# Another hand-written order of blocks in the attention core of a streaming encoder trunk

## The chip, the core and the metric

The kernel runs on one core of one Trainium2 chip, in one launch. The metric is device time in microseconds. A run of it is timed three times; one more execution is profiled, and all rows below come from that one.

## What is computed

Two layers of an encoder trunk run over 640 tokens: 512 of a new stream (the prompt) and 8 running streams of 16 tokens (the samples). Everything is in float32. Layer 1 mixes its tokens by stick-breaking attention with 16 heads of 64; each running stream also attends to 1024 cached keys and values. The part that the change concerns is this (cut):

```python
def sb_core(q, k, v, q_pos, k_pos):
    z = einsum('bqhd,bkhd->bhqk', q, k) * SB_SCALE
    mask = k_pos[None, :] < q_pos[:, None]
    log_keep = where(mask, log_sigmoid(-z), 0.0)
    after = lax.cumsum(log_keep, axis=3, reverse=True) - log_keep
    w = where(mask, exp(log_sigmoid(z) + after), 0.0)
    return einsum('bhqk,bkhd->bqhd', w, v)
```

The rest (pooling mixer, four gated feed-forward halves, norms, embeddings, the projections of values and outputs) is not touched.

## The kernel before

The program is written by hand for each engine: a list of instructions in program order for TensorE, ScalarE, VectorE, POOL and SP, tied by counting semaphores. An engine does its list in order, so a wait holds all that is behind it. Nothing is reordered by a scheduler.

The attention core works on 8 pairs of heads. A pair `i` has ten units `u` (UNITS): six "p" units (two heads `h`, and three parts of the keys, since a head's prompt scores do not fit one PSUM bank) and four "s" units (a block `su` of cached keys of four streams). `g = 10 i + u` numbers them all. Four PSUM banks hold the scores of unit `g` (`g % 4`), bank 4 and 5 gather the outputs, banks 6 and 7 serve in turn all other products, called events. A unit goes through these steps:

- `scores` (TensorE): the product of q and keys, for both heads of a p unit at once. It may write a bank when the weights of the unit four before have been taken from it (`wt_done`).
- `neg_abs` (VectorE) copies minus the absolute value of the scores, `exp_ln` (ScalarE) makes softplus of it in two passes. For p units `softplus` (VectorE) adds the positive part, and `suffix` (TensorE) adds the sums over later keys into the bank by a triangular matrix. For s units `sample_sums` (VectorE) runs a scan and a subtraction, `sample_rows` (ScalarE) an exp, and `suffix` is a transpose of the rows back into the bank.
- `weights` (ScalarE) takes the bank to SBUF (three buffers `wt`), and `values` (TensorE) multiplies it with the values.

The events of a pair are the projections of the next pair's q and k in two parts each (`project`: `qA`, `qB`, `kA`, `kB`, 24 matmuls each), the transposes of the cached keys (`cached_keys`, `kT su j`: four for each block, two on each bank, and `kc_t` must be filled before that block's scores), `tot` (the sums over a stream's own keys, which wait for the copies `own_sp` that VectorE makes behind the softplus of unit 1), `past` (`transpose_past`) and the new k as tokens (`keys_to_tokens`: `kt4`, `kt1`). Event number `k` uses bank `6 + k % 2` and waits until event `k - 2` has been copied out, half of the events by ScalarE and half by VectorE (`evacuate_event`). STEP_EVENTS says which events belong to unit `u`.

The order before is a loop over the units, the same on each engine: at unit `u` TensorE does the scores of `u`, the key turns of STEP_EVENTS, the sums (`suffix`) of unit `u - 2`, the values of unit `u - 4`, and then projections. ScalarE does exp and ln of `u`, the copies, and the weights of `u - 2`; VectorE the copies, `neg_abs` of `u + 1` and the softplus or sums of `u`. `save` steps of the last pair stand at units 2 and 4, weight conversions (`cvt_to`, ScalarE and VectorE, 1024 columns each) at units 1 and 6; in the last pair splits of the outputs (`split_o`) and the conversion of the output weights stand there too. Behind the loop `out_early` does most of the output projection for four token tiles.

SP issues the loads in order: for sample block `n` the keys of block `n + 1` (they wait for the turn of block `n - 1`, since there are two buffers), then the values of block `n` (they wait for the values product of block `n - 2`), then a weight unit at blocks 0 and 2 of a pair. A block's keys and its values are 1 MB each in four DMAs, a weight unit 0.5 MB.

Of the kernel before, what the change touches and what calls it, by code (L numbers as in the profile page):

```python
# [5 lines left out]
P = 128  # L6
# [18 lines left out]
TILES = TOKENS // P  # L25
PROMPT_TILES = SEQ // P
# [3 lines left out]
PAIRS = HEADS // 2  # L30
# [6 lines left out]
ACT = mybir.ActivationFunctionType  # L37
# [21 lines left out]


STEP_EVENTS = {
    0: [("kT", 0, 0), ("kT", 0, 1)],
    1: [("kT", 0, 2), ("kT", 0, 3)],
    2: [("tot",), ("qA",)],
    3: [("kT", 1, 0), ("kT", 1, 1)],
    4: [("kT", 1, 2), ("kT", 1, 3)],
    5: [("past",), ("qB",)],
    6: [("kT", 2, 0), ("kT", 2, 1)],
    7: [("kT", 2, 2), ("kT", 2, 3), ("kA",)],
    8: [("kT", 3, 0), ("kT", 3, 1), ("kB",), ("kT", 3, 2), ("kT", 3, 3)],  # L70
    9: [("kt4",), ("kt1",)],
}
OF_NEXT = ("qA", "qB", "kA", "kB", "kt4", "kt1")
ON_ACT = ("qA", "kA", "kB", "kt4")
# [7 lines left out]
def events_of(i, u):  # L82

    out = []
    for event in STEP_EVENTS.get(u, []):
        owner = i + 1 if event[0] in OF_NEXT else i - 1 if event[0] == "past" else i
        if 0 <= owner < PAIRS:
            out.append((owner, event))
    return out


def number_events():

    order = [(0, (name,)) for name in OF_NEXT]
# [93 lines left out]
def streaming_trunk(nc, x_prompt, x_sample, cache_k, cache_v, state_pool, p_prompt, p_sample, ln_g, ln_b, ffn_w1,  # L188
# [12 lines left out]
    with ExitStack() as ctx:  # L201
# [85 lines left out]
        o_t = v_tok  # L287
# [208 lines left out]
        def attend(pe, split_of, feature_major, out_early):  # L496
# [54 lines left out]
            def event(i, key):  # L551

                {"q": project, "k": cached_keys if key[0] == "kT" else keys_to_tokens if key[0][1] == "t" else project,
                 "t": own_totals, "p": transpose_past}[key[0][0]](i, key)

            def scores(i, u):

                g = NU * i + u
# [82 lines left out]
                ins.then_inc(pv_done, 2)  # L641

            pe.wait_ge(v_done, 2 * TILES)
            for name in OF_NEXT:
                event(0, (name,))
            for i in range(PAIRS + 1):
                for u in range(NU if i < PAIRS else 5):
                    events = events_of(i, u)
                    if i < PAIRS and not (u and u - 1 in TWO_HEADS_AT):
                        scores(i, u)  # L650
                    late = [e for e in events if e[1][0] != "kT"]
                    if u != 8:
                        for owner, key in events:
                            if key[0] == "kT":
                                event(owner, key)
                    else:
                        for owner, key in events[0:2]:
                            event(owner, key)
                    behind = (i, u - 2) if u >= 2 else (i - 1, u - 2 + NU)
                    if 0 <= behind[0] < PAIRS:  # L660
                        suffix(*behind)
                    if u == 2 and i < PAIRS:
                        event(i, ("tot",))
                    behind = (i, u - 4) if u >= 4 else (i - 1, u - 4 + NU)
                    if 0 <= behind[0] < PAIRS and behind[1] not in TWO_HEADS_AT:
                        values(*behind)
                    for owner, key in late:
                        if key[0] != "tot":
                            event(owner, key)
                    if u == 8:  # L670
                        for owner, key in events[-2:]:
                            if key[0] == "kT" and i < PAIRS:
                                event(owner, key)
                    if i == PAIRS and u < 4:
                        out_early(u)
            event(PAIRS - 1, ("past",))

        block = ctx.enter_context(nc.Block())

# [226 lines left out]
        def _(se):  # L906
# [73 lines left out]
            def attend_act():  # L980
                def exp_ln(g):

                    n = cols_of(g % NU)
                    e = e_buf[:, g % 2, 0:n]
                    se.wait_ge(na_done, g + 1)
                    se.activation(e, e, ACT.Exp).then_inc(el_done, 1)  # L986
                    se.wait_ge(el_done, 2 * g + 1)
                    se.activation(e, e, ACT.Ln, bias=1.0).then_inc(el_done, 1)

                def sample_rows(i, u):  # L990

# [19 lines left out]
                for name in OF_NEXT:  # L1011
                    evacuate_event((0, (name,)))
                for i in range(PAIRS + 1):
                    for u in range(NU if i < PAIRS else 5):
                        g = NU * i + u
                        if i < PAIRS:
                            exp_ln(g)
                        for key in events_of(i, u):
                            evacuate_event(key)
                        before = (i, u - 1) if u else (i - 1, NU - 1)  # L1020
                        if 0 <= before[0] < PAIRS and UNITS[before[1]][0] == "s":
                            sample_rows(*before)
                        if 2 <= g < NU * PAIRS + 2:
                            weights(g - 2)
                        if u == 2 and i:

                            if i == 1:
                                se.wait_ge(v_stored, 32 * TILES)
                            se.wait_ge(pv_done, NU * (i - 1) + 8)
                            se.activation(o_t[:, i - 1, 0:PROMPT_TILES, :].rearrange("p t n -> p (t n)"), ps[:, 4, :],  # L1030
                                          ACT.Copy).then_inc(ot_act, 1)
                        if u == 4 and i:
                            se.wait_ge(pv_done, NU * i)
                            se.activation(o_past[:, :, :], ps[:, 5, P:3 * P].rearrange("p (g n) -> p g n", g=2), ACT.Copy)
                            se.activation(o_t[:, i - 1, PROMPT_TILES, :], ps[:, 5, 0:P], ACT.Copy).then_inc(past_saved, 1)
                        if i < PAIRS - 1 and u == 1:
                            cvt_to(first_qk + 2 * i + 4)
                        if i < PAIRS - 2 and u == 6:
                            cvt_to(first_qk + 2 * i + 5)
                        if i == PAIRS - 1 and u in (1, 2, 3):  # L1040
                            split_o(2 * u - 2)
                            split_o(2 * u - 1)
                        if i == PAIRS - 1 and u == 6:
                            split_o(6)
                            cvt_to(first_out + 3)
                        if i == PAIRS and u == 0:
                            cvt_to(first_out + 4)
                split_o(PAIRS - 1)

            for st in stages:  # L1050
# [101 lines left out]
        def _(ve):  # L1152
# [121 lines left out]
            def attend_dve():  # L1274
# [57 lines left out]
                for name in OF_NEXT:  # L1332
                    evacuate_event((0, (name,)))
                neg_abs(0)
                for i in range(PAIRS):
                    for u in range(NU):
                        g = NU * i + u
                        for key in events_of(i, u):
                            evacuate_event(key)
                        if g + 1 < NU * PAIRS:  # L1340
                            neg_abs(g + 1)
                        if UNITS[u][0] == "p":
                            softplus(i, u)
                        else:
                            sample_sums(i, u)
                        if i < PAIRS - 1 and u == 1:
                            cvt_to(first_qk + 2 * i + 4)
                        if i < PAIRS - 2 and u == 6:
                            cvt_to(first_qk + 2 * i + 5)
                        if i == PAIRS - 1 and u in (1, 2, 3):  # L1350
                            split_o(2 * u - 2)
                            split_o(2 * u - 1)
                        if i == PAIRS - 1 and u == 6:
                            split_o(6)
                            cvt_to(first_out + 3)
# [403 lines left out]
```

## Time and profile before

| | before |
|---|---|
| median of 3 runs (lowest to highest) | 2782.53 us (2782.09 to 2782.71) |
| profiled execution | 2782.01 us, its span 2780.3 us |
| TensorE busy | 2597.4 us, 93% of the span |
| VectorE, ScalarE, POOL busy | 1104.5, 846.9, 77.3 us |
| granted clock of TensorE, mean | 0.977 of 2.4 GHz |
| DMA | 259.07 MB, 93 GB/s in the mean |

The span runs from the first to the last instruction; the 1.7 us beside it belong to the launch. Busy times add up what an engine's instructions took, and matmuls overlap, so a sum of matmul times can pass the time that they cover. Where a row names a releaser, it is the instruction whose end freed the one that waited.

### The profile page before, as it was taken

To read this page: it belongs to the slowest core of one execution; us is meant where nothing else is said; L and a number is where in the kernel's file an instruction comes from. 1 tells how busy PE (TensorE), PEld (TensorE's weight loads), DVE (VectorE), ACT (ScalarE), POOL (GpSimd) and SP (SyncE) were. 2 spreads that over 40 slices of the span, in tenths; PEclk is the share of its full clock that TensorE was granted. 3 is DMA by queue.
4 is the path that set the end of the run, shared out by engine and by line. 5 is a ranking of instruction groups with operands and counts; after the bars stand their busy time and mean duration, and the time that the engine had idled before them with its cause. 6 is when DMAs were issued, how large, how long until landed. Compare 5 with 4: busy or idle time off the path is not lost.

```text
span 2780.3 us, 37476 instructions
## 1 busy us (share of the span) xinstructions
PE 2597.4 (93%) x16164; PEld 2314.0 (83%) x16164; DVE 1104.5 (40%) x1529; ACT 846.9 (30%) x1263; POOL 77.3 (3%) x169
## 2 busy tenths in 40 slices
PE   7999999799999998999999997888887899999997
PEld 7998998699899977998899785656654799899976
DVE  3323334633223266432232515445445633233265
ACT  3212221332122133422222324444444322122133
POOL 3000000100000000000000010000000000000000
PEclk9999999799999999999999999999998999999998
DMA  5213221332222122322222144665556232232120
GB/s 159 76 58 97 74 73 42 93 99 73 72 76 76 57 87 61 99 76 63 82 76 72 59 135 124 177 174 164 157 143 188 76 92 68 68 91 76 54 99 38
DMA packets 376612, 259.07 MB, mean 93 GB/s; under 512 B 10433, under 2 KB 339137, under 8 KB 376448
## 3 DMA queue, kind: packets, MB, share of 16 engines
q1 hardware_dynamic: 371344, 239.64, 29.4%
q0 software_dynamic: 5104, 17.04, 1.9%
q8 instruction: 128, 2.10, 0.3%
q14 instruction: 36, 0.29, 0.0%
HBM read 248.22 MB, written 8.42 MB: 92 GB/s over the span
## 4 chain that ended last, share of the span: by engine, by line
PE 82%; DVE 9%; ACT 4%; DMA 2%; issue 2%; SPq 0%; ACTq 0%; DVEq 0%
PE ps L1494 75%; PE ps L498 5%; DVE ring L1174 1%; DMA raw<-in_ffn_w_dram 1%; PE ps L530 1%; ACT ring L924 1%; DVE x L1223 1%; DVE x L1224 1%; DVE stats L1184 1%; ACT x L937 1%; DVE s_sum L1320 1%; DVE xt_lo L1234 1%; PE ps L1551 1%; ACT wt L1003 1%; DVE kc_t L1249 0%
## 5 line engine op out<-in xcount | busy, mean ns | idle before, releaser
L1494 PE MATMUL ps<-xt_hi,ring 128*128 128x384 f32 (+1 forms) x6144 | 1354.1, 311 | 36.8 <-DVE xt_lo L1234 16.2
L1494 PEld LDWEIGHTS ps<-xt_hi,ring 128*128 128x128 f32 x6144 | 1043.6, 191 | 47.1 <-DVE ring L1174 22.1
L1494 PE MATMUL ps<-xt_lo,ring 128*128 128x256 f32 (+1 forms) x3072 | 953.5, 310 | 0.0
L1494 PEld LDWEIGHTS ps<-xt_lo,ring 128*128 128x128 f32 x3072 | 587.0, 191 | 0.2
L1494 PE MATMUL ps<-ring,h_hi 128*128 128x512 f32 x1760 | 549.0, 391 | 0.0
L924 ACT ACTIVATE ring<-raw 128x1024 fp32r<-128x1024 f32 x326 | 324.9, 1028 | 443.6 <-PE ps L1494 350.7
L1174 DVE TENSOR_TENSOR ring<-raw,ring 128x1024 fp32r<-128x1024 f32 x326 | 381.9, 1199 | 161.8 <-ACT ring L924 157.3
L1494 PEld LDWEIGHTS ps<-ring,h_hi 128*128 128x128 f32 x1760 | 332.1, 189 | 68.8
L1377 DVE SCALAR_TENSOR_TENSOR act<-act,ps 128x384 f32<-128x384 f32 (+1 forms) x176 | 85.8, 488 | 687.3 <-PE ps L1494 687.3
L1494 PE MATMUL ps<-ring,h_lo 128*128 128x512 f32 x880 | 343.8, 391 | 0.0
L1072 ACT ACTIVATE h_hi<-act 128x384 fp32r<-128x384 f32 (+1 forms) x176 | 82.8, 471 | 646.4 <-DVE act L1377 646.4
L1494 PE MATMUL ps<-ring,xt_hi 128*128 128x512 f32 (+1 forms) x720 | 229.0, 392 | 23.1 <-DVE ring L1174 16.8
L1494 PEld LDWEIGHTS ps<-ring,h_lo 128*128 128x128 f32 x880 | 166.1, 189 | 33.8
L1494 PEld LDWEIGHTS ps<-ring,xt_hi 128*128 128x128 f32 x720 | 138.1, 196 | 54.4 <-DVE ring L1174 14.3
L1066 ACT ACTIVATE act<-ps 128x384 f32<-128x384 f32 (+1 forms) x176 | 77.0, 437 | 253.4 <-PE ps L1494 251.4
L1494 PE MATMUL ps<-ring,xt_lo 128*128 128x512 f32 (+1 forms) x360 | 139.6, 388 | 0.0
L1383 DVE TENSOR_TENSOR h_lo<-act,h_hi 128x384 fp32r<-128x384 f32 (+1 forms) x176 | 86.6, 492 | 92.1 <-ACT h_hi L1072 92.1
L1281 DVE TENSOR_SCALAR e_buf<-ps 128x512 int32<-128x512 int32 (+1 forms) x80 | 53.0, 662 | 160.0 <-PE ps L498 160.0
L1209 DVE SCALAR_TENSOR_TENSOR x<-x,ps 128x512 f32<-128x512 f32 x50 | 34.2, 685 | 185.6 <-PE ps L1494 185.6
L530 PE MATMUL ps<-ident,k_raw 128*128 128x128 f32 x512 | 74.8, 285 | 15.7 <-ACT kc_t L970 10.6
L530 PEld LDWEIGHTS ps<-ident,k_raw 128*128 128x128 f32 x512 | 57.7, 145 | 33.4 <-issue 30.7
L986 ACT ACTIVATE e_buf<-e_buf 128x512 f32<-128x512 f32 (+1 forms) x80 | 48.6, 608 | 111.4 <-DVE e_buf L1281 110.8
(130 smaller groups left out, 1550.6 us busy)
## 6 DMA issues: line engine op xcount, KB each, us to landing
raw<-in_ffn_w_dram SPq DMA_DIRECT2D x256, 512.0 KB, 4.1
k_raw<-in_cache_k_dram SPq DMA_DIRECT2D x128, 256.0 KB, 5.4
v_raw<-in_cache_v_dram SPq DMA_DIRECT2D x128, 256.0 KB, 3.9
raw<-in_sb_w_in_dram SPq DMA_DIRECT2D x24, 512.0 KB, 6.1
raw<-in_ple_w_gate_dram SPq DMA_DIRECT2D x16, 512.0 KB, 4.1
g_b<-in_ln_g_dram POOLq DMA_DIRECT2D x8, 512.0 KB, 3.9
b_b<-in_ln_b_dram POOLq DMA_DIRECT2D x8, 512.0 KB, 5.2
raw<-in_ffn_w_dram SPq DMA_DIRECT2D x16, 256.0 KB, 3.6
```

The costliest lines, as they stand in the source:

```text
L498: return pe.matmul(out, w, xx, start=start, stop=True, skip_group_check=True)
L530: ins = pe.transpose(ps[:, bank, kb * P:(kb + 1) * P], k_raw[:, sample % 2, j, kb, :], ident[:])
L924: se.activation(ring[:, slot_of(u), 0, 0:cols_in(u)], raw[:, raw_slot(u), 0:cols_in(u)], ACT.Copy).then_inc(w_hi_done, 1)
L986: se.activation(e, e, ACT.Exp).then_inc(el_done, 1)
L1066: se.activation(act[:, PART[p]], ps[:, 2 * ((n - 1) % 2), 0:PART[p].stop - PART[p].start], ACT.Silu).then_inc(act_done, 1)
L1072: se.activation(h_hi[:, i, PART[p]], act[:, PART[p]], ACT.Copy).then_inc(h_hi_done, 1)
L1174: ve.tensor_tensor(ring[:, slot_of(u), 1, 0:n], raw[:, raw_slot(u), 0:n], ring[:, slot_of(u), 0, 0:n].bitcast(F32), ALU.subtract).then_inc ...
L1209: ve.scalar_tensor_tensor(dst, dst, ALPHA, ps[:, n % 4, :], ALU.mult, ALU.add).then_inc(x_upd, 1)
L1281: ve.tensor_scalar(e_buf[:, g % 2, 0:n].bitcast(I32), ps[:, g % 4, 0:n].bitcast(I32), SIGN, None, ALU.bitwise_or).then_inc(na_done, 1)
L1377: ve.scalar_tensor_tensor(act[:, PART[p]], act[:, PART[p]], 0.5, ps[:, 2 * ((n - 1) % 2) + 1, 0:PART[p].stop - PART[p].start], ALU.mult, A ...
L1383: ve.tensor_tensor(h_lo[:, i, PART[p]], act[:, PART[p]], h_hi[:, i, PART[p]].bitcast(F32), ALU.subtract).then_inc(h_lo_done, 1)
L1494: return pe.matmul(out, w, xx, start=first, stop=last, skip_group_check=True)
```

## The change

The loop over units goes, and each engine gets its order written out for a pair. Sizes, buffers, banks and the waits of each step stay; STEP_EVENTS is changed so that the events are numbered in the new order, which sets who shares a bank with whom. The first key turn of block 0 moves to the end of the pair before, ahead of `kt4` and `kt1`. The diff, cut (SP and POOL have no edit of their own):

```diff
 STEP_EVENTS = {
-    0: [("kT", 0, 0), ("kT", 0, 1)],
-    1: [("kT", 0, 2), ("kT", 0, 3)],
-    2: [("tot",), ("qA",)],
...
+    0: [("kT", 0, 2), ("kT", 0, 3)],
+    1: [("qA",)],
+    2: [("kT", 1, 0), ("kT", 1, 1), ("tot",)],
+    3: [("kT", 1, 2), ("kT", 1, 3)],
+    4: [("qB",)],
+    5: [("kT", 2, 0), ("kT", 2, 1), ("past",)],
+    6: [("kT", 2, 2), ("kT", 2, 3)],
+    7: [("kA",)],
     8: [("kT", 3, 0), ("kT", 3, 1), ("kB",), ("kT", 3, 2), ("kT", 3, 3)],
-    9: [("kt4",), ("kt1",)],
+    9: [("kT", 0, 0), ("kT", 0, 1), ("kt4",), ("kt1",)],
 }
```

TensorE:

```diff
+            for i in range(PAIRS):
+                follows = i + 1 < PAIRS
+                scores(i, 0)
+                turn_keys(i, 0, 1)
+                if i:
+                    suffix(i - 1, 8)
+                    values(i - 1, 7)
+                    suffix(i - 1, 9)
+                if follows:
+                    project(i + 1, ("qA",))
+
+                scores(i, 2)
+                suffix(i, 0)
+                turn_keys(i, 1, 0)
+                if i:
+                    values(i - 1, 8)
+                own_totals(i, ("tot",))
+
+                scores(i, 3)
+                turn_keys(i, 1, 1)
+                suffix(i, 1)
+                if i:
+                    values(i - 1, 9)
+
+                suffix(i, 2)
+                values(i, 1)
+                if follows:
+                    project(i + 1, ("qB",))
+
+                scores(i, 5)
+                suffix(i, 3)
+                turn_keys(i, 2, 0)
+                if i:
+                    transpose_past(i - 1, ("past",))
+
+                scores(i, 6)
+                turn_keys(i, 2, 1)
+                suffix(i, 4)
+                values(i, 2)
+
+                suffix(i, 5)
+                values(i, 4)
+                if follows:
+                    project(i + 1, ("kA",))
+
+                scores(i, 8)
+                turn_keys(i, 3, 0)
+                suffix(i, 6)
+                if follows:
+                    project(i + 1, ("kB",))
+                turn_keys(i, 3, 1)
+
+                suffix(i, 7)
+                scores(i, 9)
+                if follows:
+                    turn_keys(i + 1, 0, 0)
+                values(i, 5)
+                if follows:
+                    keys_to_tokens(i + 1, ("kt4",))
+                    keys_to_tokens(i + 1, ("kt1",))
+
+            last = PAIRS - 1
+            suffix(last, 8)
+            values(last, 7)
+            out_early(0)
+            suffix(last, 9)
```

ScalarE, from the middle of a pair:

```diff
+                    exp_ln(g + 5)
+                    weights(g + 3)
+                    turned(i, 2, 0)
+                    if i < PAIRS - 2:
+                        cvt_to(first_qk + 2 * i + 5)
...
+                    exp_ln(g + 6)
+                    sample_rows(i, 5)
+                    turned(i, 2, 1)
+                    weights(g + 4)
...
+                    weights(g + 7)
+                    exp_ln(g + 9)
+                    sample_rows(i, 8)
+                    if follows:
+                        turned(i + 1, 0, 0)
+                        evacuate_event((i + 1, ("kt4",)))
```

VectorE, likewise:

```diff
+                    neg_abs(g + 5)
+                    turned(i, 2, 0)
+                    if i:
+                        evacuate_event((i - 1, ("past",)))
+                    sample_sums(i, 5)
+                    if i < PAIRS - 2:
+                        cvt_to(first_qk + 2 * i + 5)
...
+                    neg_abs(g + 6)
+                    neg_abs(g + 7)
+                    turned(i, 2, 1)
+                    softplus(i, 6)
+                    softplus(i, 7)
+                    if last:
+                        for c in range(2, 6):
+                            split_o(c)
+                        cvt_to(first_out + 3)
+
+                    neg_abs(g + 8)
+                    turned(i, 3, 0)
+                    sample_sums(i, 8)
```

In the built program the start of a pair stood so on TensorE before (the scores of both heads are the products of `q_t` and `k_t` with their mask, `k_raw` rows are key turns, `relu_s` rows the sums of sample units, `wt,v_tok` the values of a p unit, `one,own_sp` the own sums):

```order
L521 MATMUL ps<-ident,k_t_84 128x128 x5
L498 MATMUL ps<-q_t_83,k_t_84 128x128 x4
L498 MATMUL ps<-q_t_83,k_t_84 128x256 x2
L498 MATMUL ps<-mask_r,ident_r 128x384 x2
L530 MATMUL ps<-ident,k_raw 128x128 x8
L609 MATMUL ps<-ident,relu_s 128x128 x4
L530 MATMUL ps<-ident,k_raw 128x128 x8
L609 MATMUL ps<-ident,relu_s 128x128 x4
L498 MATMUL ps<-wt,v_tok 64x512 x2
L498 MATMUL ps<-kc_t,q_blk_74 32x512 x4
L498 MATMUL ps<-sp_p,neg_tri 128x512
L498 MATMUL ps<-sp_p,neg_ones 128x128
```

and stands so now, with one key turn ahead of the values of sample unit 5 and the tokens of k, one behind the scores, and the first rows of the next q's projection (`xt_hi`, `ring`) ahead of the first sample scores:

```order
L531 MATMUL ps<-ident,k_raw 128x128 x8
L499 MATMUL ps<-v_raw,wt 32x128 x16
L522 MATMUL ps<-ident,k_t_84 128x128 x5
L499 MATMUL ps<-q_t_83,k_t_84 128x128 x4
L499 MATMUL ps<-q_t_83,k_t_84 128x256 x2
L499 MATMUL ps<-mask_r,ident_r 128x384 x2
L531 MATMUL ps<-ident,k_raw 128x128 x8
L605 MATMUL ps<-ident,relu_s 128x128 x4
L499 MATMUL ps<-wt,v_tok 64x512 x2
L605 MATMUL ps<-ident,relu_s 128x128 x4
L1649 MATMUL ps<-xt_hi,ring 128x384
L1649 MATMUL ps<-xt_lo,ring 128x384
```

The two key turns that stood behind the scores are thus parted, and the sample scores that stood right behind the values have the projection ahead of them.

On VectorE the stretch from the copies of the next q to the softplus of unit 7 was, before (`e_buf` rows are `neg_abs`, `kc_t` rows key copies, `sp_p` softplus, `s_sum` and the `relu_s` behind it the sample sums, `v_tok` the adds of the past output):

```order
L1256 TENSOR_SCALAR act<-ps 128x256
L1263 COPY q_blk<-act 64x8x16 x2
L1281 TENSOR_SCALAR e_buf<-ps 128x512
L1320 SCALAR_TENSOR_TENSOR s_sum<-e_buf,s_sum,relu_s 128x512
L1323 TENSOR_TENSOR relu_s<-ps,s_sum 128x512
L1249 COPY kc_t<-ps 128x512
L1281 TENSOR_SCALAR e_buf<-ps 128x512
L1297 SCALAR_TENSOR_TENSOR sp_p<-ps,e_buf 128x512
L1174 TENSOR_TENSOR ring<-raw,ring 128x1024
L1249 COPY kc_t<-ps 128x512
L1281 TENSOR_SCALAR e_buf<-ps 128x512
```

and is now:

```order
L1400 TENSOR_SCALAR relu_s<-ps 128x512
L1362 COPY kc_t<-ps 128x512
L1385 TENSOR_TENSOR v_tok<-v_tok,ps 64x128 x2
L1433 SCALAR_TENSOR_TENSOR s_sum<-e_buf,s_sum,relu_s 128x512
L1436 TENSOR_TENSOR relu_s<-ps,s_sum 128x512
L1287 TENSOR_TENSOR ring<-raw,ring 128x1024
L1394 TENSOR_SCALAR e_buf<-ps 128x512 x2
L1362 COPY kc_t<-ps 128x512
L1410 SCALAR_TENSOR_TENSOR sp_p<-ps,e_buf 128x512 x2
```

The copy of the scores of unit 6 (`e_buf`) stood ahead of the scan of block 1; now the scan, its subtraction and the weight split stand ahead of it, and the copies of units 6 and 7 follow each other.

## Rows read from the trace of the kernel before

**Rows 1.** Windows: length, busy (instructions) of each engine, PEclk, DMA, GB/s.

```profile
1666.99:1725.22 58.23, 46.98 (x353) 33.54 (x352) 27.23 (x44) 25.91 (x46) 4.35 (x7) 0.97 0.39 110
1725.22:2082.05 356.83, 299.35 (x2575) 211.74 (x2575) 173.97 (x281) 167.09 (x305) 22.17 (x37) 0.99 0.58 163
2082.05:2168.05 86.00, 65.19 (x490) 42.95 (x490) 39.01 (x57) 37.12 (x65) 5.39 (x10) 0.90 0.54 161
```

**Rows 2.** Waits of TensorE, pairs 1 to 6: total us, times, longest.

```profile
PE ps L498 <- ACT wt L1003: 17.9, 13, 1.6
PE ps L1494 <- ACT kc_t L970: 11.3, 6, 2.0
```

**Rows 3.** Timeline of TensorE, pair 2: start us, us, instructions [idle before].

```profile
1875.93 1.13 PE L498 MATMUL ps<-act,k_t 64*128 64x512 f32 x4
...
1877.27 1.06 PE L530 MATMUL ps<-ident,k_raw 128*128 128x128 f32 x8
1878.16 0.81 PE L498 MATMUL ps<-sp_p,neg_tri 128*128 128x384 f32 x2
...
1879.33 1.08 PE L498 MATMUL ps<-v_raw,wt 128*32 128x128 f32 x32
1880.35 1.23 PE L530 MATMUL ps<-ident,k_raw 128*128 128x128 f32 x8
...
1884.00 0.41 PE L1494 MATMUL ps<-xt_hi,ring 128*128 128x384 f32 x1 [1.99 <-ACT kc_t L970]
...
1895.63 1.36 PE L530 MATMUL ps<-ident,k_raw 128*128 128x128 f32 x8
```

**Rows 4.** Groups by form, 1670 to 2150: busy us, mean ns, idle before.

```profile
L1281 DVE TENSOR_SCALAR e_buf<-ps 128x512 int32<-128x512 int32 x63 | 43.4, 689 | 110.5 <-PE ps L498 110.5
...
L986 ACT ACTIVATE e_buf<-e_buf 128x512 f32<-128x512 f32 x64 | 40.2, 629 | 99.2 <-DVE e_buf L1281 98.6
...
L970 ACT ACTIVATE kc_t<-ps 128x512 f32<-128x512 f32 x64 | 37.2, 581 | 3.9 <-PE ps L530 3.5
...
L1323 DVE TENSOR_TENSOR relu_s<-ps,s_sum 128x512 f32<-128x512 f32 x32 | 22.1, 692 | 1.1
...
L1174 DVE TENSOR_TENSOR ring<-raw,ring 128x1024 fp32r<-128x1024 f32 x17 | 20.6, 1222 | 8.5 <-ACT ring L924 8.4
L1320 DVE TENSOR_TENSOR_SCAN s_sum<-e_buf,s_sum,relu_s 128x512 f32<-128x512 f32 x16 | 20.5, 1280 | 0.4
...
L994 ACT ACTIVATE relu_s<-relu_s 128x512 f32<-128x512 f32 x32 | 20.1, 628 | 7.9 <-DVE relu_s L1323 6.9
...
L1272 DVE TENSOR_TENSOR v_tok<-v_tok,ps 64x128 f32<-64x128 f32 x14 | 4.0, 286 | 6.4 <-PE ps L548 6.2
```

**Rows 5.** SP's timeline, landing of four key loads, TensorE's wait in pair 7.

```profile
1857.31 2.02 SPq L725 DMA_DIRECT2D v_raw<-in_cache_v_dram  x4
...
L715 SPq DMA_DIRECT2D k_raw<-in_cache_k_dram x4: 703/950/1422, 1859.9 to 1863.4; - x4
...
DMA to landing us min/median/max: 5.3/5.5/6.1
...
2094.41 2.10 SPq L725 DMA_DIRECT2D v_raw<-in_cache_v_dram  x4
...
2111.09 1.97 PE L530 MATMUL ps<-ident,k_raw 128*128 128x128 f32 x8 [2.28 <-DMA k_raw<-in_cache_k_dram]
```

**Rows 6.** The chain of waits, two k projections: start us, us, what.

```profile
1823.36 5.99 PE ps L1494 x24
...
1884.00 4.40 PE ps L1494 x24
```

**Rows 7.** Timeline of TensorE at the end of the attention core.

```profile
2131.83 1.08 PE L498 MATMUL ps<-v_raw,wt 128*32 128x128 f32 x32
...
2143.99 0.77 PE L1494 MATMUL ps<-ring,xt_hi 128*128 128x512 f32 x1 [5.05 <-DVE ring L1174]
...
2168.05 0.50 PE L1494 MATMUL ps<-ring,xt_hi 128*128 128x512 f32 x1 [2.38 <-DVE xt_lo L1329]
```

More of the change, by code:

```diff
@@ L85, in events_of @@
     for event in STEP_EVENTS.get(u, []):
-        owner = i + 1 if event[0] in OF_NEXT else i - 1 if event[0] == "past" else i
+        ahead = event[0] in OF_NEXT or u == 9
+        owner = i + 1 if ahead else i - 1 if event[0] == "past" else i
         if 0 <= owner < PAIRS:
@@ L92, in number_events @@
 def number_events():
-    order = [(0, (name,)) for name in OF_NEXT]
+    order = [(0, event) for event in [("qA",), ("qB",), ("kA",), ("kB",)] + STEP_EVENTS[9]]
     for i in range(PAIRS + 1):
@@ L643, in attend @@
             pe.wait_ge(v_done, 2 * TILES)
[L644 to L675, printed above, removed]
@@ L676, in attend, with turn_keys @@
-            event(PAIRS - 1, ("past",))
+            def turn_keys(i, su, half):
+                for j in (2 * half, 2 * half + 1):
+                    cached_keys(i, ("kT", su, j))
+            for name in OF_NEXT[0:4]:
+                project(0, (name,))
+            turn_keys(0, 0, 0)
+            keys_to_tokens(0, ("kt4",))
+            keys_to_tokens(0, ("kt1",))
+            for i in range(PAIRS):
[50 more added lines that the diff above has]
+                    keys_to_tokens(i + 1, ("kt1",))
@@ L678, in streaming_trunk @@
+            last = PAIRS - 1
[3 more added lines that the diff above has]
+            suffix(last, 9)
+            values(last, 8)
+            out_early(1)
+            values(last, 9)
+            out_early(2)
+            transpose_past(last, ("past",))
+            out_early(3)
         block = ctx.enter_context(nc.Block())
@@ new lines, in turned, with save_prompt, save_samples @@
+                def turned(i, su, half):
+                    evacuate_event((i, ("kT", su, 2 * half)))
+                def save_prompt(i):
+                    if i == 0:
+                        se.wait_ge(v_stored, 32 * TILES)
+                    se.wait_ge(pv_done, NU * i + 8)
+                    se.activation(o_t[:, i, 0:PROMPT_TILES, :].rearrange("p t n -> p (t n)"), ps[:, 4, :],
+                                  ACT.Copy).then_inc(ot_act, 1)
+                def save_samples(i):
+                    se.wait_ge(pv_done, NU * (i + 1))
+                    se.activation(o_past[:, :, :], ps[:, 5, P:3 * P].rearrange("p (g n) -> p g n", g=2), ACT.Copy)
+                    se.activation(o_t[:, i, PROMPT_TILES, :], ps[:, 5, 0:P], ACT.Copy).then_inc(past_saved, 1)
@@ new lines, in attend_act @@
+                for name in OF_NEXT[0:4]:
+                    evacuate_event((0, (name,)))
+                turned(0, 0, 0)
+                evacuate_event((0, ("kt4",)))
+                for i in range(PAIRS):
+                    g = NU * i
+                    follows = i + 1 < PAIRS
+                    last = not follows
+                    exp_ln(g)
+                    if i:
+                        sample_rows(i - 1, 9)
+                    turned(i, 0, 1)
+                    if i:
+                        weights(g - 2)
+                    exp_ln(g + 1)
+                    if i:
+                        weights(g - 1)
+                    if follows:
+                        cvt_to(first_qk + 2 * i + 4)
+                    if follows:
+                        evacuate_event((i + 1, ("qA",)))
+                    if i:
+                        save_prompt(i - 1)
+                    exp_ln(g + 2)
+                    weights(g)
+                    turned(i, 1, 0)
+                    exp_ln(g + 3)
+                    sample_rows(i, 2)
+                    turned(i, 1, 1)
+                    weights(g + 1)
+                    if i:
+                        save_samples(i - 1)
+                    exp_ln(g + 4)
+                    weights(g + 2)
+                    if follows:
+                        evacuate_event((i + 1, ("qB",)))
+                    exp_ln(g + 5)
[4 more added lines that the diff above has]
+                    if last:
+                        split_o(0)
+                        split_o(1)
+                    exp_ln(g + 6)
+                    sample_rows(i, 5)
+                    turned(i, 2, 1)
+                    weights(g + 4)
+                    if last:
+                        split_o(2)
+                        split_o(3)
+                    exp_ln(g + 7)
+                    weights(g + 5)
+                    if follows:
+                        evacuate_event((i + 1, ("kA",)))
+                    if last:
+                        split_o(4)
+                        split_o(5)
+                        cvt_to(first_out + 3)
+                    exp_ln(g + 8)
+                    turned(i, 3, 0)
+                    weights(g + 6)
+                    if follows:
+                        evacuate_event((i + 1, ("kB",)))
+                    if last:
+                        split_o(6)
+                    turned(i, 3, 1)
+                    weights(g + 7)
+                    exp_ln(g + 9)
+                    sample_rows(i, 8)
+                    if follows:
+                        turned(i + 1, 0, 0)
+                        evacuate_event((i + 1, ("kt4",)))
@@ L1048, in attend_act @@
+                cvt_to(first_out + 4)
+                weights(NU * PAIRS - 2)
+                save_prompt(PAIRS - 1)
+                sample_rows(PAIRS - 1, 9)
+                weights(NU * PAIRS - 1)
+                save_samples(PAIRS - 1)
                 split_o(PAIRS - 1)
```

108 lines of the change are left out of this document (42 added, 66 removed).

## The prediction

> **What bounds the kernel now.** I cut the span into stretches first. The change touches only the attention core, from the first scores at 1667 us to the output projection at 2168 us, so three windows hold all that can move [rows 1]: pair 0 with 58.23 us, pairs 1 to 6 with 356.83 us (59.47 a pair), pair 7 with its tail with 86.0 us. In the middle window TensorE is busy 299.35 us, 49.9 a pair, VectorE 174 and ScalarE 167 us. TensorE is the bound, but it stands for 57.5 us, 9.6 a pair. The list of who waited for whom, next, names the releasers: not one DMA, but short evacuations and weights of ScalarE, each at one fixed place of a pair [rows 2]. The timeline shows such a place [rows 3]: the k projection of the next pair starts 1.99 us late, behind a key copy. The copy itself takes 0.58 us; it is late because ScalarE, in order, did weights, a weight conversion and an exp and ln first. So a pair's length is TensorE's work plus the waits that three hand-written orders cause.
>
> **What the change removes, adds and moves.** No instruction is added or taken out on any engine; each has its old size, and every buffer and bank is the old one. ScalarE's functions stay those of one table. So the work on TensorE, VectorE, ScalarE, POOL and SP is as before, and only waits can change. I first reduce a pair to pure work. Of the 49.9 us busy, 0.65 are two stretches at half clock in six pairs (1.6 us in a projection [rows 6], a little beside it), and 0.75 are stops inside key turns, whose two halves wait for two banks: 1.23 and 1.36 us in two of them against 1.06 undisturbed, with a third like them [rows 3]. Work is 48.5 us; what stands beside it at full clock is 9.6 + 0.75 = 10.3 us.
>
> Then I walk the new order of one pair, engine by engine, each step at the mean of its row [rows 4]; the overlap of queued neighbours and the tenth of a microsecond at a change of engine about cancel. Four places remain where TensorE must wait.
>
> - The sums of sample block 1. VectorE now does, in this order, the two adds of the past output (0.57), the scan (1.28) and its subtraction (0.69), a weight split (1.22), and the first copy of scores 6 (0.69); ScalarE then exp and ln (1.26) and the exp of sample block 1 (0.63). That is 6.35 us after the past output is turned. TensorE has scores, a key turn, sums and values to do meanwhile, which take 4.42 us by the same four blocks in the trace (1875.93 to 1880.35 [rows 3]). Wait: 1.9 to 2.0 us.
> - The turn of the new k into tokens needs the bank that ScalarE empties after the last sample's exp, ln, the exp of block 2 and one key copy: 0.69 + 1.26 + 0.63 + 0.58 = 3.16 us after the scores. A key turn and sample values (0.89 + 1.02) cover 1.9. Wait: 1.3 us.
> - The past output's turn needs the bank of the first key turn of block 2, emptied behind exp, ln and one weight pass: 3.0 us against sums and a turn, 1.2 + 0.9. Wait: 0.9 us.
> - Before the first values of a pair the saves of the last pair's outputs must be done: scan, subtraction, exp, key copy, weights and two small saves, near 4.8 us, against a turn, two sums and values, 3.6. Wait: 1.2 us.
>
> Five more of 0.1 to 0.35 us make 1.1. Sum 6.5 us instead of 10.3. The old waits are gone because the next pair's projections (up to 4.4 us each) now stand where exp, ln and key copies run: the first part of q behind the sums that are left of the last pair, the first part of k behind the second values of the two heads.
>
> **Pairs 1 to 6:** 6 x (10.3 - 6.5) = 22.8 us less. **Pair 0** has no sums or values of a pair before it: 48.5 - 4.4 = 44.1 us of work; the walk leaves 7 us of waits, and a key turn done ahead of it costs 0.6. With its old stretch at half clock (2 us) 53.8 instead of 58.2: 4.4 less. **Pair 7** has no projections to hide anything. It reaches the key turn of block 2 about 3 us sooner, but must wait for those keys, and then ScalarE and VectorE convert three output weights (3 x 1.22 on VectorE [rows 4]) ahead of block 2's exp, which makes the last key turn wait some 4.5 us: 1 us more in all. From the values of block 1 (2131.83) to the projection (2168.05) the trace has 36.2 us, with a wait of 5.05 for the fourth output weight [rows 7]. That weight is loaded behind the same values, so its wait stays at 3.7; but the sums and values of two units now run before it, and the last split is covered by the fourth early projection: 3.5 less. Together 2.5 less.
>
> Sum: 22.8 + 4.4 + 2.5 = 29.7 us off the profiled execution's 2782.0, half a microsecond under the median of the runs shown (2782.53): **2752 us**.
>
> **Queues that it is moved past.** SP is in order: the values of block 0 are loaded when the last pair's block 2 values are done, then a weight unit, then keys of block 2. From the first issue (1857.31) the last of those keys starts at 1863.4 and lands 5.3 to 6.1 us later: 11.4 to 12.2 us [rows 5]. Before, both parts of the q projection stood between those values and that key turn; now the larger part stands ahead of both, and the way between is 11.3 us of work and 1.2 of waits, 12.5. I price a miss at nothing, with 0.3 to 1.1 us in hand; without that hand every pair pays the difference. The next key loads, queued behind values of block 1, have two more in hand. POOL's sums of later blocks end some 10 us before they are read.
>
> **The clock.** The k projection of one pair took 5.99 us where it takes 4.40, both 24 matmuls [rows 6]; it ran at 1.2 GHz, half the clock, behind a wait of some two microseconds, while four of the seven pairs with a like wait kept 2.4 GHz. The sum keeps as many such stretches as before. The Trainium skill, "TensorE: Matmul & The Clock Gate", section "A second HAM failure mode: psum-queue depth-cycling", says that frequent small idles of TensorE between groups, from cycling through PSUM banks, make the clock fall and recover in turn; ten short waits a pair at bank turns are that pattern. The trace agrees only now and then. By that rule each of seven k projections would pay, not three.
>
> **The rivals.**
> *Half clock in each pair.* The longest new wait stands just ahead of the k projection, as the old one did. Seven times 1.6 us instead of three: 6.4 us more, 2758. Against it: four pairs escaped. Chance 0.10.
> *The waits come back.* In-order engines may pass each delay on, so that the ring of exp, ln, sums and weights keeps its length: 2777 to 2787. For it: ScalarE and VectorE stand idle half of the time and still are late. Against it: four of the old places have no like in the walk. Chance 0.06.
> *Keys become the bound, slower.* In pair 7 the keys of block 2 came 16.7 us after the values ahead of them (2094.41 to 2111.09) and held TensorE for 2.28 [rows 5]. If every pair's keys needed 17.5 us, because loads now bunch together, each would lose 5 us at that turn: 8 x 5 = 40 against 29.7, so 2792. It decides from 16.2 us on (12.5 + 29.7/8). Against it: pair 7 had three output weights in between, 3.5 MB and not 2.5. Chance 0.07.
> *TensorE alone.* If waits fell to 2 us a pair: 6 x 8.3 + 8 + 4 = 62 off, 2720. The four walks above speak against it. Chance 0.05.
> That the change does not do what it says is excluded by the order of the built program, shown above; only its times are open.
>
> **How the numbers follow.** My forecast has 0.72. Its own bounds: the walk's waits off by a third either way (2.2 us x 7 = 15 us) give 2737 to 2767; with the half-clock rival inside, **2736 to 2768** holds 0.8. A measurement here can tell about 0.2% (5.6 us) from no change. Faster: 0.72 + 0.10 + 0.05 + 0.03 of the returning waits = 0.90. Same: the other 0.03 and 0.01 of the keys. Slower: 0.06 of the keys.
>
> **What would show it.** Right: pairs of 55 to 56 us; TensorE's waits in pairs 1 to 6 near 40 us, with the relu exp of ScalarE and the key copy ahead of the token turn as their main releasers, at 2 and 1.3 us each; no wait on the own sums' copy. Wrong: a DMA among the releasers in every pair (keys), pairs of 59 us with other releasers (waits come back), or k projections of 6 us in most pairs (clock).

## The result, and the profile after

| | before | after |
|---|---|---|
| median (lowest to highest) | 2782.62 us (2782.09 to 2782.82, 4 runs) | 2759.95 us (2754.71 to 2762.83, 4 runs) |
| profiled execution | 2782.01 us | 2757.95 us, its span 2756.2 us |

The ratio is 0.9917, 95% interval 0.99 to 0.9934: faster by 0.8%, 22.7 us. The forecast was 2752 (2736 to 2768). The runs of after spread by 8 us, those of before by 0.7. Of all the runs below two are slow ones, 2944.75 and 5137.22 us, both in the experiment with the q projection, and count in its median of 2782.77 us alone (2782.21 without them).

The windows of after, cut where those of [rows 1] are cut, at the first scores of pairs 0, 1 and 7 and at the end of the last early projection (length, busy of PE, PEld, DVE, ACT, POOL, then PEclk, the mean granted clock of TensorE as a share of 2.4 GHz, DMA share, GB/s):

```profile
1670.56:1724.97 54.41, 46.44 (x353) 33.47 (x352) 29.04 (x45) 24.83 (x45) 3.66 (x6) 0.97 0.42 116
1724.97:2056.43 331.46, 297.20 (x2575) 210.66 (x2574) 178.10 (x282) 165.10 (x305) 23.05 (x36) 0.99 0.63 175
2056.43:2146.06 89.63, 64.95 (x483) 43.09 (x483) 39.16 (x58) 38.45 (x66) 6.07 (x10) 0.85 0.53 157
```

Against [rows 1] each stretch gives:

| stretch | before | after | difference | forecast |
|---|---|---|---|---|
| ahead of the attention core (code unchanged) | | | +2.4 | 0 |
| from the first q projection to the first scores | 15.51 | 16.64 | +1.1 | with pair 0 |
| pair 0 | 58.23 | 54.41 | -3.8 | -4.4 |
| pairs 1 to 6 | 356.83 | 331.46 | -25.4 | -22.8 |
| pair 7 and tail | 86.00 | 89.63 | +3.6 | -2.5 |
| behind it (code unchanged) | | | -2.1 | 0 |
| sum | | | -24.1 | -29.7 |

TensorE's list of waits in pairs 1 to 6 of after (in total, times, longest):

```profile
PE ps L605 <- ACT relu_s L1039: 13.5, 18, 1.9
PE ps L522 <- ACT kc_t L1015: 7.2, 6, 1.2
PE ps L549 <- ACT kc_t L1015: 5.7, 6, 1.0
PE ps L499 <- ACT v_tok L1072: 5.1, 6, 0.8
PE ps L499 <- ACT wt L1048: 1.2, 6, 0.2
```

All releasers of [rows 2] at their old places are gone, and no DMA and no own sums' copy is in the list. It adds up to 32.7 us; the whole list of before, 57.9. The places are those of the walk. TensorE's timeline in pair 2, all its rows with a wait:

```profile
1784.46 0.66 PE L605 MATMUL ps<-ident,relu_s 128*128 128x128 f32 x4 [0.31 <-ACT relu_s L1039]
...
1798.39 0.66 PE L605 MATMUL ps<-ident,relu_s 128*128 128x128 f32 x4 [0.24 <-ACT relu_s L1039]
...
1799.89 1.09 PE L499 MATMUL ps<-wt,v_tok 128*64 128x128 f32 x12 [0.85 <-ACT v_tok L1072]
...
1808.12 0.41 PE L549 MATMUL ps<-ident,o_past 128*128 128x128 f32 x2 [0.95 <-ACT kc_t L1015]
...
1814.85 0.66 PE L605 MATMUL ps<-ident,relu_s 128*128 128x128 f32 x4 [1.90 <-ACT relu_s L1039]
1815.71 0.87 PE L499 MATMUL ps<-wt,v_tok 128*64 128x384 f32 x4 [0.21 <-ACT wt L1048]
...
1834.63 0.73 PE L522 MATMUL ps<-ident,k_t 128*128 128x128 f32 x5 [1.20 <-ACT kc_t L1015]
```

Forecast were 1.9 to 2.0 for the sums of block 1 (measured 1.90), 1.3 for the token turn (1.20), 0.9 for the past output (0.95) and 1.2 for the first values (0.85).

In pair 7 the list of waits of after says something else; the rows are its three longest:

```profile
PE ps L531 <- DMA k_raw<-in_cache_k_dram: 8.4, 2, 6.8
PE ps L531 <- ACT kc_t L1015: 7.6, 1, 7.6
PE ps L1649 <- DVE ring L1287: 4.6, 1, 4.6
```

All waits listed there add up to 24.7 us, and to 20.1 us before. VectorE's timeline shows what is ahead of the scores of unit 8 in that pair:

```profile
2097.05 3.02 DVE L1442 TENSOR_TENSOR xt_lo<-v_tok,xt_hi 128x640 fp32r<-128x640 f32 x4
2099.99 3.49 DVE L1287 TENSOR_TENSOR ring<-raw,ring 128x1024 fp32r<-128x1024 f32 x3
2103.40 0.68 DVE L1394 TENSOR_SCALAR e_buf<-ps 128x512 int32<-128x512 int32 x1
```

Four splits of the outputs and three of the output weights, 6.4 us, hold the copy of those scores, on which ScalarE's exp, ln and the key copies behind them wait; the last key turn starts at 2106.03, 7.61 us late.

### The profile page after: what moved, and what is told of

It is laid out like the page before. It is cut to its first block and busy times, and to the rows that moved or that the text cites. A ratio compares the mean times of both kernels' runs of the same rounds, so it can differ in the third digit from the quotient of the medians.

```text
span 2756.2 us, 37476 instructions
## 1 busy us (share of the span) xinstructions
PE 2596.5 (94%) x16164; PEld 2315.2 (84%) x16164; DVE 1108.5 (40%) x1529; ACT 844.1 (31%) x1263; POOL 78.1 (3%) x169
## 3 DMA queue, kind: packets, MB, share of 16 engines
q1 hardware_dynamic: 371344, 239.64, 29.7%
```

## The experiments

All ran on one chip on which the kernel before took 2787.45 and 2788.11 us (medians of the two groups of runs). The **walk** is the theory of the prediction: TensorE's time is its work plus the waits that the three orders leave at named places, and each can be taken away alone. The rival is the **ring**: a delay taken away at one place comes back at another.

**The changed kernel again.**

> The changed kernel once more, as the yardstick of the next three runs and to see what its times spread over. Walk theory (length = TensorE's work + waits that the in-order lists of ScalarE and VectorE cause): near 2758 us, pairs 1 to 6 of 55.2 us, 1.9 us of wait ahead of the sums of sample block 1 in each pair. If the spread of the first times (2754.7 to 2762.8) comes from pair 7, its waits for keys and the time at half clock differ from the first profile (6.8 us, and 7.6 us behind a key copy) while the pairs do not; if it comes from the pairs, their lengths differ.

2757.39 us (2753.45 to 2766.19), ratio 0.9903 (0.9884 to 0.9921). Undisturbed pairs (those with a PEclk of 1.00) are 55.17 to 55.20 us again, but the two pairs at a PEclk of 0.97 are now 1 and 4, where they were 0 and 3, and pair 7 up to the last past turn takes 79.94 us instead of 84.72. Pairs 0 to 6 add up to 385.87 and 386.01 us, so the 4.5 us between the two profiled executions come from pair 7: there the longest wait for keys is 5.7 instead of 6.8 us and that for the fourth output weight 3.3 instead of 4.6, while the one at the last key turn is 7.6 in both. What made the run of 2766.19 us long no profile shows.

**One weight split later.**

```diff
                     sample_sums(i, 5)
-                    if i < PAIRS - 2:
-                        cvt_to(first_qk + 2 * i + 5)
...
                     neg_abs(g + 6)
                     neg_abs(g + 7)
+                    if i < PAIRS - 2:
+                        cvt_to(first_qk + 2 * i + 5)
                     turned(i, 2, 1)
```

> One edit on VectorE: the split of a weight unit (1.2 us) in the middle of a pair goes from ahead of the copies of scores 6 and 7 to behind them (pairs 0 to 5). Walk theory: the longest wait of a pair, 1.9 us ahead of the sums of sample block 1, falls by one split to 0.7 to 0.8 us in six pairs, nothing else grows: 6.8 us faster than the changed kernel, near 2751. Rival (the ring of exp, ln, sums and weights keeps its length, so a wait taken away comes back at the next place): the wait falls, another grows by as much, and the time stays within 1 us of the changed kernel's.

2749.37 us (2741.82 to 2755.33), ratio 0.9862 (0.9841 to 0.9883). Its list of waits in pairs 1 to 6 begins:

```profile
PE ps L605 <- ACT relu_s L1039: 7.9, 18, 0.8
PE ps L522 <- ACT kc_t L1015: 7.2, 6, 1.2
PE ps L549 <- ACT kc_t L1015: 5.4, 6, 1.0
```

The longest wait fell from 1.9 to 0.8, nothing came back in the other rows, and each of pairs 1 to 6 is 54.04 to 54.08 us: 1.1 less, as walked, in pairs 1 to 5, while pair 6, which has no weight split, took 54.04 before and 54.08 now. The windows of pairs 1 and 3 of this kernel, behind them pairs 2 and 3 of after:

```profile
1720.07:1774.11 54.04, 49.25 (x431) 34.77 (x430) 30.08 (x48) 27.69 (x51) 3.69 (x6) 1.00 0.64 182
...
1828.15:1882.23 54.08, 49.30 (x430) 34.90 (x429) 30.09 (x48) 27.69 (x51) 3.70 (x6) 1.00 0.67 182
```

```profile
1780.14:1835.29 55.15, 49.24 (x430) 34.86 (x429) 29.87 (x48) 27.68 (x51) 3.87 (x6) 1.00 0.64 178
1835.29:1892.02 56.73, 50.83 (x431) 36.42 (x430) 29.89 (x48) 27.67 (x51) 3.87 (x6) 0.97 0.62 174
```

All seven pairs have PEclk 1.00 in this profiled execution, the shortest of the four runs (2741.82 us, mean clock 0.981); the others have mean clocks of 0.977 to 0.979, and no profile shows which stretches lowered them. The ring falls here: the median is 8 us under that of the changed kernel, and the intervals do not meet (0.9883 and 0.9884 are their nearest ends).

**Output weights loaded behind the last pair's keys of block 2.**

```diff
                 if sample + 1 < 4 * PAIRS:
                     load_keys(sample + 1)
+                if i == PAIRS - 1 and su == 1:
+                    for key in load_order[raw_at[first_out]:raw_at[first_out] + RAWS]:
+                        load_unit(key)
                 load_values(sample)
...
-                if i == PAIRS - 1 and su == 0:
-                    for key in load_order[raw_at[first_out]:raw_at[first_out] + RAWS]:
-                        load_unit(key)
```

> One edit on SP, last pair only: the first three output weight units (1.5 MB) are loaded behind the keys of sample block 2, not ahead of them. If pair 7 is held by those keys: the wait of 6.8 us for them falls by about 5 (1.5 MB at 290 GB/s) to 1 to 2 us, the half clock behind it goes too, and the time falls by 5 to 8 us. Rival (the keys are not what matters, since the conversions of the output weights on ScalarE and VectorE hold the last key turn anyway): the wait for keys falls, the wait of 7.6 us behind the key copy grows by as much, and the time stays within 1 us.

2758.48 us (2750.84 to 2760.16), ratio 0.9891 (0.9876 to 0.9906): no gain that can be told from the changed kernel. The longest wait for keys falls to 3.2 us, but the wait at the last key turn is still 6.0 and that for the fourth output weight grows to 5.0. So with these three loads moved the wait for keys is about half as long, and that alone gives nothing. Neither forecast holds in full: the time stayed, but the wait at the key turn did not grow, and the experiment before, which left this pair as it was, shows 6.0 there too. That the conversions behind the keys still hold the pair fits the next experiment; it is not shown by this one.

**The last conversions of output weights behind the key copies of block 3.**

```diff
-                        cvt_to(first_out + 3)
...
                     turned(i, 3, 1)
+                    if last:
+                        cvt_to(first_out + 3)
```

(on ScalarE and on VectorE)

> One edit on ScalarE and VectorE, last pair only: the three output weight conversions go from ahead of the exp of unit 8 and the copy of its scores to behind the last key copies. If these conversions hold pair 7: the wait of 7.6 us at the last key turn falls to 4 us or less (three splits of 1.2 us on VectorE less), 3.5 to 5 us faster, with less half clock. Rival (the conversions must be done before the early output projection anyway): the wait moves there and the time stays within 1 us of the changed kernel's.

2755.24 us (2750.04 to 2758.57), ratio 0.9883 (0.9868 to 0.9898). The waits of pair 7:

```profile
PE ps L531 <- DMA k_raw<-in_cache_k_dram: 7.1, 2, 5.6
PE ps L605 <- ACT relu_s L1039: 5.8, 4, 3.8
PE ps L531 <- ACT kc_t L1015: 2.6, 1, 2.6
```

The wait at the last key turn falls from 7.6 to 2.6, that for the fourth weight is gone, and 2 us come back at the sums of block 3 (3.8 instead of 1.8). Pair 7 up to the past turn takes 74.29 us, against 79.94 to 84.72 in the two profiles of the changed kernel. The two medians differ by only 2 us, with overlapping intervals, so the gain is shown in the profile (the shortest of the four runs), not in the time.

**The first part of the next q projection back behind the own sums.**

```diff
-    1: [("qA",)],
-    2: [("kT", 1, 0), ("kT", 1, 1), ("tot",)],
+    2: [("kT", 1, 0), ("kT", 1, 1), ("tot",), ("qA",)],
...
-                if follows:
-                    project(i + 1, ("qA",))
...
                 own_totals(i, ("tot",))
+                if follows:
+                    project(i + 1, ("qA",))
```

(and ScalarE's two copies of it behind those of the own sums)

> One part of the change undone: the first part of the next q's projection stands behind the own sums again, on TensorE and in ScalarE's copies. Walk: the sums over own keys and the key turn ahead of them then wait some 2.7 us in each pair for the copies that the projection hid (against 0.1 in the changed kernel): 2.5 to 3.0 us a pair, 18 to 21 us in seven pairs, so near 2776 us, and TensorE's list of waits shows the new wait at the first sample scores or the own sums. Rival (the place of this projection isn't where the gain comes from; in-order engines give it back elsewhere): within 5 us of the changed kernel.

2782.77 us (2778.77 to 2785.67), ratio 0.9982 (0.9972 to 0.9992): 25 us over the changed kernel, where 18 to 21 were expected, and most of the gain of 30 us that it shows on this chip. The waits new in pair 3 of its timeline:

```profile
1857.45 1.09 PE L530 MATMUL ps<-ident,k_raw 128*128 128x128 f32 x8 [1.35 <-DMA k_raw<-in_cache_k_dram]
...
1860.77 0.31 PE L498 MATMUL ps<-one,own_sp 128*32 128x1 f32 x16 [1.21 <-ACT kc_t L1014]
```

Together 2.56 us, near the 2.7 expected, but half of it is a wait for keys, which I had not named; the other waits of the pair stay. It is so in each of pairs 1 to 6:

```profile
PE ps L530 <- DMA k_raw<-in_cache_k_dram: 9.5, 6, 1.8
```

Undisturbed pairs are 58.36 and 58.46 us, 3.2 more than in the changed kernel, or 22 us in seven; and four of seven pairs show a PEclk of 0.94 or 0.97, where it had two. So this projection hides a copy and a key load alike.

**Both key turns of block 0 behind the scores again.**

```diff
-    0: [("kT", 0, 2), ("kT", 0, 3)],
+    0: [("kT", 0, 0), ("kT", 0, 1), ("kT", 0, 2), ("kT", 0, 3)],
...
-    9: [("kT", 0, 0), ("kT", 0, 1), ("kt4",), ("kt1",)],
+    9: [("kt4",), ("kt1",)],
...
                 scores(i, 0)
+                turn_keys(i, 0, 0)
...
                 scores(i, 9)
-                if follows:
-                    turn_keys(i + 1, 0, 0)
                 values(i, 5)
```

(the copies and the second turn accordingly)

> One part of the change undone: both key turns of block 0 stand behind the first scores of their pair again, with their copies. Walk: the wait of 1.2 us at the token turn goes, since the key copy is no longer ahead of it, and the second key turn stops some 1.15 us behind the scores or the first sample scores wait for its copy: -0.5 us a pair, 0 to 9 us less than the changed kernel. Rival (parting the two key turns is what brings the gain): 10 us or more over the changed kernel.

2753.81 us (2744.96 to 2757.72), ratio 0.9876 (0.985 to 0.9903): 3.6 us under the changed kernel in the median, with overlapping intervals. In the profile undisturbed pairs are 54.67 to 54.70 us, 0.5 less, as walked: the 1.2 at the token turn goes, and 0.61 and 0.33 stand at the key turns. So parting the two turns, the one move across a pair's border, gains nothing and costs half a microsecond a pair.

**The key copy ahead of the last exp and ln on ScalarE.**

```diff
                     weights(g + 7)
+                    if follows:
+                        turned(i + 1, 0, 0)
                     exp_ln(g + 9)
                     sample_rows(i, 8)
                     if follows:
-                        turned(i + 1, 0, 0)
                         evacuate_event((i + 1, ("kt4",)))
```

> ScalarE copies the next pair's first turned keys ahead of exp and ln of unit 9 and of the exp of sample block 2; nothing else moves. Walk: the wait of 1.2 us at the token turn goes in seven pairs: 7 to 8 us less than the changed kernel, near 2750. Rival (the ring of exp, ln, sums and weights keeps its length, the 0.6 us that the exp comes later is paid at the next pair's first sums): within 3 us of the changed kernel, the wait standing at the relu turn or the weights of a later unit.

2753.92 us (2750.52 to 2756.14), ratio 0.9878 (0.9863 to 0.9893). Undisturbed pairs are 54.12 to 54.15 us, 1.05 less; the wait at the token turn is gone and the list has no other in its place. The medians differ by 3.5 us of the 7 expected, with overlapping intervals, so this gain too is shown in the profile only; it has three pairs below PEclk 1.00 instead of two.

**All of it together**: the split, load, conversion and key copy moves from above, and the past output's turn one place later on TensorE, its add on VectorE behind the sums of block 1. One more move came with it that the expectation does not name: ScalarE's second key copy of block 1 goes behind the saves of the last pair's outputs (cut):

```diff
                 turn_keys(i, 2, 0)
-                if i:
-                    transpose_past(i - 1, ("past",))
                 scores(i, 6)
+                if i:
+                    transpose_past(i - 1, ("past",))
                 turn_keys(i, 2, 1)
...
                     sample_rows(i, 2)
-                    turned(i, 1, 1)
                     weights(g + 1)
                     if i:
                         save_samples(i - 1)
+                    turned(i, 1, 1)
```

> Together: the weight split behind the copies of units 6 and 7, the output weights loaded behind the last keys, their last conversion behind unit 8's weights, the key copy ahead of exp and ln of unit 9, and the past output's turn behind the scores of unit 6 (its add on VectorE behind the sums of block 1). Walk: each pair loses the waits of 1.2 and 0.9 us and 1.1 of the 1.9 us: pairs of 51.5 to 52.5 us, pair 7 some 6 to 10 us shorter; 2720 to 2738 us. Rival (waits come back in order): pairs of 54 us as with the split alone, and 2742 or more.

2727.46 us (2723.49 to 2729.28), ratio 0.9782 (0.9768 to 0.9797): 60 us under the kernel before and 30 under the changed one (2757.39 in the earlier group). Its waits in pairs 1 to 6:

```profile
PE ps L531 <- DVE v_tok L1387: 6.6, 6, 1.3
PE ps L605 <- ACT relu_s L1039: 3.1, 12, 0.3
PE ps L499 <- ACT v_tok L1072: 2.2, 6, 0.4
PE ps L531 <- DMA k_raw<-in_cache_k_dram: 1.5, 3, 0.6
PE ps L499 <- ACT wt L1048: 1.0, 3, 0.4
```

Pairs are 51.85 to 52.77 us at a PEclk of 1.00, and pair 7 takes 71.55 us at a PEclk of 0.95. Keys begin to be waited for in three pairs. The pairs came out near the walk in sum, but not term by term: the move of the past output took its wait away (5.7 us in six pairs) and brought as much back at the key turn behind it (6.6, the row at the head), so it gained nothing there by itself. What made up for it is that the sums' waits fell by more than the split alone took (13.5 to 3.1) and those of the first values from 5.1 to 2.2; which of the moves did that was not tried singly. So for this one wait the ring was right.

## Why the prediction was right, and where it was not

**Pairs 1 to 6** (forecast 22.8, measured 25.4): right in mechanism and size. The four walked waits lie within 0.35 us of the trace. The forecast for a pair at full clock, 48.5 of work and 6.5 of waits, makes 55.0; pair 2 took 55.15, of which TensorE was busy 49.24, 0.3 of it in a stop inside a key turn (1.36 for 1.06), so 48.9 of work and 6.2 of waits: two errors, 0.4 and 0.3, that nearly cancel. What is left over are two things: pair 6 has no weight split and is 54.04 us, 1.1 under the others, and one pair instead of two ran partly at half clock (56.73 against 55.15, 1.6 us). The second is luck of the execution: in the second profile two of these pairs did, and the stretch took 333.13 us, 23.7 less.

**Pair 0** (forecast 4.4 with the turn ahead of it): 3.8 less the 1.1 by which the stretch ahead grew, 2.7. The turn done ahead was priced at 0.6, and the waits at 7; the window less TensorE's busy time is 8.0 (54.41 less 46.44).

**Pair 7 and tail** (forecast 2.5 less, measured 3.6 more): up to the values of block 1 the pair took 55.33 us against 49.78, 5.6 more. The step that failed is "which makes the last key turn wait some 4.5 us: 1 us more in all". The wait was 7.61. I had put three splits of output weights ahead of block 2's exp on VectorE and left out the four splits of the outputs (3.02 us) that stand there too, though the diff shows them; 4.5 and 3.0 make 7.5. Both stand on VectorE's way in the timeline; a run showed it for the conversions alone, and none moved the splits of the outputs. The wait for the keys of block 2, 2.28 before [rows 5], became 6.84; I had reckoned with it but had given it no size of its own. The tail, from the values of block 1 on, gave 1.9 instead of 3.5: the fourth output weight was waited for by 4.57, forecast 3.7, and the sums by 1.78. TensorE also had a PEclk of 0.85 in this window against 0.90 [rows 1], for which the forecast had no term; the two key turns behind the long waits took 1.97 and 1.94 us, where those at full clock took 1.04 to 1.09 in this pair:

```profile
2083.96 1.97 PE L531 MATMUL ps<-ident,k_raw 128*128 128x128 f32 x8 [6.84 <-DMA k_raw<-in_cache_k_dram]
...
2106.03 1.94 PE L531 MATMUL ps<-ident,k_raw 128*128 128x128 f32 x8 [7.61 <-ACT kc_t L1015]
```

Moving the conversions took 5 us of the wait at the key turn and the wait for the weight away; moving the loads took half of the wait for keys away and no time that can be told.

**The queues.** "I price a miss at nothing" held: in pairs 1 to 6 no key load is waited for. How little was in hand the q projection's way back shows: without it, keys are late in all six of these pairs, by 1.8 us at most and 9.5 in all. The rival that keys bind was right in pair 7 alone for this change.

**The clock.** The prediction kept as many stretches at half clock as before, three; there were two, in both profiles. They stand where the prediction looked for them, behind the sums' wait of block 1 (1.9 us, 1.5 in pair 0; in the new order it stands just ahead of the k projection): in the seven profiles that keep this wait two to four of the seven pairs are below 1.00, and 17 of the 20 stretches at half clock in pairs 0 to 6 stand behind it, the other three behind waits of 1.8 to 3.0 us elsewhere (by the timelines' rows). The two profiles in which it is shorter (0.8 and 0.3 us) show none in these pairs; both were the shortest of their four runs. The Trainium skill, "TensorE: Matmul & The Clock Gate", section "A second HAM failure mode: psum-queue depth-cycling", blames frequent small idles between groups. The trace agrees only in part: with only one of a pair's seven waits shortened, by 1.1 us, and the other six kept, no such pair is left in that profile. What decides whether a given pair falls is open: the same program had other pairs fall in its second profile, most waits of 1.9 us are followed by full clock, and so are the waits of 2.6 and 2.9 us ahead of the last key turn of pair 7 (the run with the conversions moved and the one with all moves). "Ten short waits a pair" is high: the list of before has 49 in six pairs, 8 a pair.

**The rivals.** That waits come back was wrong in each single move within a pair, and right in part in pair 7 (2 us of 5 with the conversions; with the loads no gain in time was left) and for the past output's turn in the run with all moves. The other side, slower, didn't come. The signs named were pairs of 55 to 56 us (54.04 to 56.73), the list near 40 us (32.7), the relu exp and the key copy ahead of the token turn at its head (both are), and no wait on the own sums' copy (none).

## What to carry to other kernels

Where in-order engines feed each other at fixed places, walk one period of the new order with the means of the trace's rows: here it gave each wait to some tenths, and for three single moves it told what they do to a pair's length (1.1, 1.05 and 0.5 us). Walk the last period by itself, with everything that stands only there (splits, conversions, other loads), since what hides work in the others is missing in it. Try the parts of such a change singly: undoing one projection's place gave back 25 of the gain's some 30 us, and one of the moves made with it cost half a microsecond a pair.

## What the runs showed that I had not expected

In the profiled execution a wait shortened from 1.9 to 0.8 us paid twice: 1.1 us in each pair that had it, and no pair had a stretch at 1.2 GHz behind it any more, 1.6 us each. Whether the second holds in every execution isn't shown: the other three runs of that kernel were 4.5 to 13.5 us longer. And the change seems to have made the time less steady, though with four runs a group: runs of the changed kernel lie 8 to 13 us apart in the two groups, where those of before lay 0.7 us apart in the first and 6 and 9 in the two groups of the experiments; pair 7 of one and the same program took 79.94 us at a PEclk of 0.89 and 84.72 at 0.84.
